# The next attention group's projections in pieces between the steps of the prompt attention, in one block

**Trace summary.** One profiled execution on the slowest core, in us unless ns is written; L12 is line 12 of the kernel. 1 busy time (PEld: TensorE's weight loads), 2 busy tenths in 40 slices (PEclk: granted clock), 3 DMA queues, 4 the chain that ended last, 5 costly groups with the idle time before them and its releaser, 6 DMA issues. The chain is left out here.

```text
span 3109.8 us, 63150 instructions
## 1 busy us (share of the span) xinstructions
PE 2763.6 (89%) x27386; PEld 2282.9 (73%) x27386; DVE 1177.9 (38%) x2663; ACT 1003.0 (32%) x2011; POOL 416.5 (13%) x366
## 2 busy tenths in 40 slices
PE   6779595789999999999986999986999999999695
PEld 3667474556666666666665888886999999999584
DVE  2110201437777777777775100023322222222423
ACT  2110201145555555555544101012333222333312
POOL 0000000011112111111110111010222122221010
PEclk9879596889999999999996999998999999999898
DMA  3211203210101001001001011020111111111011
GB/s 144 85 65 40 97 15 117 78 42 11 35 3 35 27 11 35 13 24 34 3 14 51 23 44 44 23 104 28 48 48 40 47 47 47 43 44 47 31 42 64
DMA packets 58930, 139.42 MB, mean 45 GB/s; under 512 B 5168, under 2 KB 37168, under 8 KB 53584
## 3 DMA queue, kind: packets, MB, share of 16 engines
q1 hardware_dynamic: 54672, 117.22, 11.0%
q10 hardware_dynamic: 4032, 18.88, 1.8%
HBM read 119.54 MB, written 16.54 MB: 44 GB/s over the span
## 5 line engine op out<-in xcount | busy, mean ns | idle before, releaser
L1564 PE MATMUL psum<-hT,rkv_w 128*64 128x256 f32 (+1 forms) x3072 | 412.8, 395 | 10.1 <-DMA rkv_w<-in_w_pair 8.8
L1564 PEld LDWEIGHTS psum<-hT,rkv_w 128*64 128x64 f32 x3072 | 213.0, 138 | 114.8 <-issue 30.5
L163 PE MATMUL psum<-ff_high,ff_w_high 128*128 128x352 f32 x768 | 247.7, 323 | 0.0
L163 PE MATMUL psum<-ff_low,ff_w_high 128*128 128x352 f32 x768 | 246.3, 321 | 0.0
L163 PE MATMUL psum<-ff_high,ff_w_low 128*128 128x352 f32 x768 | 246.1, 320 | 0.0
L1886 POOL TENSOR_TENSOR ff_w_low<-ff_raw,ff_w_high 128x1024 fp32r<-128x1024 f32 x64 | 153.7, 2401 | 615.2 <-ACT ff_w_high L1881 615.2
L2307 DVE TENSOR_TENSOR rwkv_out<-rwkv_out,psum 128x352 f32<-128x352 f32 x192 | 100.1, 521 | 254.6 <-PE psum L163 254.6
L163 PE MATMUL psum<-h_high,ff_w_high 128*128 128x352 f32 x576 | 185.8, 323 | 0.4 <-POOL ff_w_low L1886 0.4
L163 PE MATMUL psum<-h_high,ff_w_low 128*128 128x352 f32 x576 | 184.7, 321 | 0.0
L163 PE MATMUL psum<-h_low,ff_w_high 128*128 128x352 f32 x576 | 184.7, 321 | 0.0
L2303 DVE TENSOR_TENSOR ff_low<-ff_up,ff_high 128x352 fp32r<-128x352 f32 x96 | 57.7, 601 | 314.5 <-ACT ff_high L2287 314.5
(11 more groups left out here) (346 smaller groups left out, 5872.2 us busy)
## 6 DMA issues: line engine op xcount, KB each, us to landing
ff_raw<-in_w_ff SPq DMA_DIRECT2D x64, 512.0 KB, 3.5
rkv_w<-in_w_pair SPq DMA_DIRECT2D x24, 512.0 KB, 4.1
merge_w<-in_w_mix SPq DMA_DIRECT2D x8, 1152.0 KB, 6.3
rwkv_out<-in_kc ACTq DMA_DIRECT2D x4, 2048.0 KB, 13.3
ple_w<-in_w_ple SPq DMA_DIRECT2D x8, 640.0 KB, 3.9
rwkv_out<-in_xT SPq DMA_DIRECT2D x2, 2112.0 KB, 10.9
rwkv_out<-in_xT SPq DMA_DIRECT2D x1, 4224.0 KB, 14.7
out_yT<-y SPq DMA_DIRECT2D x8, 528.0 KB, 3.1
```

The source lines that it names most:

```text
L163: last = nc.tensor.matmul(acc[:, n, 0:TT], a[:, k, :], b[:, k, at], start=k == 0 and b is x_hi and a is w_hi, stop=k == kt - 1 and a is w_lo)
L1564: mm = nc.tensor.matmul(ahead[half[a], 0:width(v)], w3[:, k, n * P + a * C:n * P + a * C + C], hT[:, k, cols(v)], start=k == 0, stop=k == ...
```

**Starting point.**

- time, median of 3: 3109.93 us (3106.81 to 3111.95)
- profiled execution, its own time: 3111.63 us
- span in the profile: 3109.8 us
- TensorE matmul (PE) busy: 2763.6 us, 89%
- VectorE (DVE) busy: 1177.9 us, 38%
- ScalarE (ACT) busy: 1003.0 us, 32%
- mean granted TensorE clock: 0.934

**Computes.**

```python
h = rmsnorm(x, norm_mix)
z = h @ w_in                       # q, k, v of the groups are columns of z
q, k, v = z_q.reshape(gshape), z_k.reshape(gshape), z_v.reshape(gshape)
for gi in range(N_GROUPS):         # 3 groups, dilations 1, 4, 16
    d = DILATIONS[gi]
    n_back = WINDOWS[gi] // d
    qg, kg, vg = q[:, :, gi], k[:, :, gi], v[:, :, gi]
    o, l = dilated_attn_prompt(qg, kg, vg, d, n_back)                # prompt
    o, l = dilated_attn_sample(qg, kg, vg, kv_caches[gi], d, n_back) # new tokens
alpha = jax.nn.softmax(jnp.stack(lses, axis=2), axis=2)
attn = jnp.einsum('ntgh,ntghe->nthe', alpha, jnp.stack(outs, axis=2))
```

**Modification.** One block, `attention_groups`, takes the place of the nine. The first group's projections run ahead of everything as before. In each of the eight steps of a group's prompt attention TensorE also runs pieces of the next group's projections: one or two thirds of a q or k block (`query_piece`) into one PSUM bank, and one or two blocks of v (`value_piece`) into half of the bank that holds the step's output. ScalarE and VectorE evacuate each piece between their own parts of the step. There are two sets of q, k and v buffers, used in turn, and four stage buffers instead of two; ScalarE's exponentials of a step are no longer split around its copy. The loads move: weights for the next group are issued by SyncE when the old ones are used up, cached keys by ScalarE in the first step of a group. The second group's cached sample values have no buffer of their own any more: they load into the odd set of q, k, v and a small rest in `attention_ends`, where the first product with cached values waits for all of them.

```diff
+QK_TURNS = (1, 1, 2, 2, 2, 2, 1, 1)
+V_TURNS = (1, 1, 1, 1, 1, 1, 1, 2)
+ROWS = 4
+def attention_groups(nc, top, psum, hT, x_in, gain, cst_sb, wa, wb, ins, outs, qkv, vnew, K, att, ident, scratch, scores, arrive, wa_in, wb_in, tables_in, v_first, v_second):
...
+        stage = sb("stage", ROWS, STG)
+        ex, pt = sb("ex", 2, HPG, 2 * BL), sb("pt", HPG, 2, BL)
...
+        O, VA, QA = psum[:, 6, 0:AW], psum[:, 6, AW:2 * AW], psum[:, 7, 0:TT]
...
+        qk_at = lambda t: sum(QK_TURNS[:t])
+        v_at = lambda t: sum(V_TURNS[:t])
...
+                for dst, src, loaded in v_first:
+                    sp.dma_start(dst, src).then_inc(loaded, 16)
+                sp.wait_ge(full[0], 3)
+                sp.dma_start(wa[:, :], ins["w_qk"][1]).then_inc(wa_in, 16)
...
+                    if g < GROUPS - 1:
+                        sp.wait_ge(v_full[g], NB + 1)
+                        sp.dma_start(wb[:, :], ins["w_kv"][g + 1]).then_inc(wb_in, 16)
+                    else:
+                        for dst, src, loaded in v_second:
+                            sp.dma_start(dst, src).then_inc(loaded, 16)
...
+                        if g == 0 and qk_at(t) < 3 * NT <= qk_at(t + 1):
+                            sp.wait_ge(full[1], 3 * NT)
+                            sp.dma_start(wa[:, :], ins["w_qk"][2]).then_inc(wa_in, 16)
...
+                def query_piece(g, m):
+                    i, n = divmod(m, NT)
+                    if m:
+                        pe.wait_ge(evac[g], m)
+                    else:
+                        pe.wait_ge(wa_in, 16 * g + 16)
+                        pe.wait_ge(v_evac[0], NB)
+                        if g > 1:
+                            pe.wait_ge(up_done, g - 1)
+                    if m == 3 * NT:
+                        pe.wait_ge(wb_in, 16 * g + 16)
+                    for k in range(KT):
+                        last = nc.tensor.matmul(QA, weights(i)[:, k, :], hT[:, k, cols(n)], start=k == 0, stop=k == KT - 1)
+                    last.then_inc(full[g], 1)
+                def value_piece(g, b):
+                    if b:
+                        pe.wait_ge(v_evac[g], b)
+                    else:
+                        pe.wait_ge(wb_in, 16 * g + 16)
+                        pe.wait_ge(v_evac[g - 1], NB + 1)
+                    value_block(g, b, VA)
...
+                def sample_scores(g):
+                    tt = 1 if g == 0 else DS
+                    pe.wait_ge(k_in, 32 * g + 32)
+                    pe.wait_ge(k_new, 2 * g + 2)
+                    pe.wait_ge(q_up, 2 * g + 2)
+                    if g < GROUPS - 1:
+                        pe.wait_ge(evac[g + 1], 4 * NT)
+                    else:
+                        pe.wait_ge(up_done, g)
...
+                first_projection()
+                pe_s.begin(pe)
+                score_s.begin(pe)
+                for g in range(GROUPS):
+                    more = g < GROUPS - 1
+                    pe.wait_ge(evac[g], evacuated(g))
+                    pe.wait_ge(v_evac[g], NB + 1)
+                    for t in range(2):
+                        scoring(g, t)
+                    for t in range(NB):
+                        turned(g, t)
+                        if more:
+                            query_piece(g + 1, qk_at(t))
+                        if more:
+                            out_s.wait(pe, "o", at(g, t) - 1)
+                            value_piece(g + 1, v_at(t))
+                        if t + 2 < NB:
+                            scoring(g, t + 2)
+                        if more:
+                            for m in range(qk_at(t) + 1, qk_at(t + 1)):
+                                query_piece(g + 1, m)
+                            pe.wait_ge(v_evac[g + 1], v_at(t) + 1)
+                        values(g, t)
+                        if more:
+                            for b in range(v_at(t) + 1, v_at(t + 1)):
+                                out_s.wait(pe, "o", at(g, t))
+                                value_piece(g + 1, b)
+                    sample_scores(g)
...
+                def cached_keys(g):
+                    if g == 0:
+                        act.wait_ge(norm.normed, KT)
+                    else:
+                        act.wait_ge(up_full, g)
+                    for hp in range(2):
+                        act.dma_start(K[g][:, hp, :, :, 0:NCACHE], ins[f"kc{g}"][:, hp, :, :, :]).then_inc(k_in, 16)
+                def evacuate(g, m):
+                    i, n = divmod(m, NT)
+                    act.wait_ge(full[g], m + 1)
+                    if g == 2 and m == 0:
+                        act.wait_ge(kept[0], 32)
+                        act.wait_ge(k_new, 2)
+                    dst = qkv[g % 2][0 if i < 2 else 1][:, i % 2, cols(n)]
+                    nc.scalar.activation(dst, QA, ACT.Copy, scale=HD ** -0.5 if i < 2 else 1.0).then_inc(evac[g], 1)
...
+                for g in range(GROUPS):
+                    more = g < GROUPS - 1
+                    weights(g, 0)
+                    for t in range(NB):
+                        copied(g, t)
+                        if t == 0:
+                            cached_keys(g)
+                        if more:
+                            evacuate(g + 1, qk_at(t))
+                        if t + 1 < NB:
+                            weights(g, t + 1)
+                        if more:
+                            for m in range(qk_at(t) + 1, qk_at(t + 1)):
+                                evacuate(g + 1, m)
...
+                    for t in range(NB):
+                        if more:
+                            values_kept(g + 1, v_at(t))
+                        if t + 2 < NB:
+                            maxima(g, t + 2)
+                        if t == 4:
+                            sample_queries(g)
+                        output(g, t)
+                        if more:
+                            for b in range(v_at(t) + 1, v_at(t + 1)):
+                                values_kept(g + 1, b)
+                    vec.wait_ge(up_full, g + 1)
+                    nc.vector.tensor_tensor(scores[:, g, :], psum[:, 7, 0:SK], att("fresh")[:, g * SK:(g + 1) * SK], ALU.add).then_inc(up_done, 1)
...
-            pe.wait_ge(v_in, 32)
+            pe.wait_ge(v_in, 48)
...
-            v_held = [sb1(f"sample_v{g}", [P, DB, 1 if g == 0 else DS, AW]) for g in range(GROUPS - 1)]
+            v_held = sb1("sample_v0", [P, DB, 1, AW])
...
-                qT, kT, vtok = [c2q.enter_context(nc.sbuf_tensor(n, s, F32)) for n, s in (("qT", [P, 2, T]), ("kT", [P, 2, T]), ("vtok", [P, NB, AW]))]
+                qkv_even = c2q.enter_context(nc.sbuf_tensor("qkv0", [P, 4 * T + NB * AW], F32))
+                qkv = [parts(qkv_even[:, :]), parts(qkv_odd[:, :])]
+                v_mid = each(qkv_odd[:, 0:6 * DS * AW], 6)
+                v_rest = sb2("sample_v1", [P, 2, DS, AW])
+                V = [[v_held[:, b, :, :] for b in range(DB)], [*(v_mid[:, b, :, :] for b in range(6)), *(v_rest[:, b, :, :] for b in range(2))], [m[:, b, :, :] for m, of in v_late for b in range(of.stop - of.start)]]
...
-                for g in range(GROUPS):
-                    ahead = [(K[g][:, hp, :, :, 0:NCACHE], ins[f"kc{g}"][:, hp, :, :, :], k_in) for hp in range(2)]
-                    if g < GROUPS - 1:
-                        ahead += weights(g + 1)
-                    else:
-                        ahead += [(m, ins["vc2"][:, of, :, :], v2_in) for m, of in v_late[0:2]]
-                    values = [(v_held[g][:, :, :, :], ins[f"vc{g}"], v_in)] if g < GROUPS - 1 else []
-                    with ExitStack() as c3:
-                        norm = RmsNorm(nc, "mix", x_in, gain("norm_mix"), cst_sb, hT, psum, c3, ctx) if g == 0 else None
-                        attention_projection(nc, ctx, g, hT, wa, wb, wa_in, wb_in, att_loaded, psum, qT, kT, vtok, vnew, outs["k_all"][g], outs["v_all"][g], values, norm, (halves, tables_in))
-                    attention_prompt(nc, ctx, g, counts, psum, qT, kT, vtok, att, cst("ident"), scratch, ahead)
-                    sample_scores(nc, marks, g, psum, qT, kT, att, K[g], k_in, scores)
+                attention_groups(nc, ctx, psum, hT, x_in, gain("norm_mix"), cst_sb, wa, wb, ins, outs, qkv, vnew, K, att, cst("ident"), scratch, scores, (halves, tables_in), wa_in, wb_in, att_loaded,
+                                 [(v_held[:, :, :, :], ins["vc0"], v_in)], [(v_late[0][0], ins["vc2"][:, v_late[0][1], :, :], v2_in)])
                 attention_ends(nc, ctx, psum, cst("ident"), scratch, attn,
-                               [(lora_w, ins["w_lora"], lora_in), (v_late[2][0], ins["vc2"][:, v_late[2][1], :, :], v2_in), (shift0[:, :, :], ins["shift0"], shift_in), (outs["v_new"], vnew[:, :, :], v_stored)],
```

(164 more changed lines are left out.)

109 lines of the change are left out of this document (46 added, 63 removed).

**Effect.** Change in run time: -3.9%.

The new kernel takes 2985.65 us (2982.87 to 2987.55); the kernel before took 3108.37 us beside it. The ratio is 0.9605, 95% interval 0.9588 to 0.9621: 122.7 us faster. The forecast was 75 us faster.

A forecast was written before the change was run, and what follows sets the result against it. The prediction took TensorE to set the pace, through dense projections and a prompt-attention chain of short steps. About 95 us saved over the three groups, less about 20 us of new wait, gave -75 us: 3035 us, range 3010 to 3065.

The forecast's parts named there:

- The last group keeps its own chain: Last group's prompt attention: its chain stays; half of the load-issue wait and an edge save about 10 us.
- the prediction's chain: Prompt attention: short steps going TensorE, VectorE, ScalarE and back, with TensorE busy for 49.95 of the first one's 78 us.
- The pairs: First two groups' prompt attention with next projections: about 35 to 40 us saved in first, 45 to 50 in second.
- the two guesses of 8 us: First pair: estimates of about 8 us to fill the chain and 8 us of waits for single accumulators, within 143 us.
- the new wait: Before the second group's first product with cached values: values load behind the join's rows, about 20 us of TensorE wait.
- The bad case: Pairs' pieces stall engines at every turn: 5 to 6 us per piece, 21 pieces a pair; about 3130 us, chance 0.03.

**Why the gain was larger than forecast, and came from elsewhere.**

A pair is here a group's prompt attention with the next group's projections. The chain is one step's way through the engines, from its scores to its value products. A stage row is a buffer that holds a step's maxima and output until they are stored.

**The main cause of the outcome is the shorter chain of the prompt attention, not the projections that run in its gaps.** Four stage rows, maxima two steps ahead and unsplit exponentials, put alone into the kernel before, made it 73.3 us faster (3109.1 to 3035.9 us). One block instead of nine, with its moved loads, took it to 3011.3 us, 24.6 us more, net of a new wait of 16.1 us that the moved loads bring, and only the last 25.6 us, to 2985.7, come from running the pieces between the steps. The share depends on the order in which the parts are added, but not the ranking: in the one block the chain is worth 69.2 us without and 58.6 us with the pieces between, the pieces 36.2 us on the long chain and 25.6 on the short one.

**What the prediction failed in: it took the chain as given and let the pieces hide its waits.** It read 49.95 us of TensorE work in the 78 us of the first prompt attention and booked the rest, and the low clock, as what dense pieces would recover. The reading was right and the reason was wrong: the waits could be removed, and the same change removed them. The forecast is nearer to a kernel that leaves the chain as it was: with the pieces between the steps and the chain of before it took 3044.3 us, 62.2 us faster than the kernel before, where 75 were forecast. The other 58.6 us come with the shorter chain. With the short chain alone, the first prompt attention fell from 72.2 to 37.5 us and its clock rose from 0.62 to 0.89 with no piece in it. And where the chain was left long, pieces hid only part of it: with two stage rows and maxima one step ahead put back, the new kernel lost 31.1 us, 25.4 of them in the pairs. There the pieces did hide the landing of stores (VectorE waits for none), but not the late maxima: TensorE waited 1.9 to 3.3 us for the exponentials behind steps with one query piece. Another order of VectorE's work, with the maxima ahead of the copy of a value piece, was not tried and might hide more.

**"The last group keeps its own chain"** was the term that failed outright. It was given about 10 us and gained 32.6 (77.9 to 45.3), with a step of 4.00 us instead of 6.34. What it priced came about: of the 13.34 us in which TensorE waited behind ScalarE's issue of loads, 6.79 are left (2.11 and 4.68), and the 5.43 us at the edge before the sample scores are gone. The rest is the chain: alone, in the kernel before, it made the last prompt attention 19.3 us shorter. The step of before closed a ring through a store, which the prediction's chain (TensorE, VectorE, ScalarE and back) does not have: with two stage rows the next maxima had to wait until a store had landed, 29.0 us of VectorE's waits over the three groups, and four rows alone, in the kernel before, gave 28.6 us. The diff had `ROWS = 4` in its third line and the trace had the wait on the store in its list of waits; the prediction priced neither. The Trainium skill (DMA: Bandwidth & Descriptors, section "Anatomy of one DMA — SWDGE (gpsimd) path") gives a DMA on GpSimd's path a fixed cost of about 2 us, most of it the wait for the receipt of the write. The stores here, issued by SyncE, land 1.7 us after issue in the median, so the trace is of that size; how much of it is the receipt, no run here shows.

**The pairs were sized too high.** Forecast for the first pair were 143 us from first score to the end of its sample scores, of which 8 us to fill the chain and 8 us of waits for the single accumulators; it took 130.1, with TensorE busy for 125.4. The attention matmuls were 31.0 us, as estimated, and the projections 95.9 instead of 91.0 (these sums count the overlapping ends of neighbours twice); so the two guesses of 8 us, which no row carried, measured 4.7 together. Both pairs and their earlier start gained 107.6 us where about 85 were forecast. So of the 48.8 us by which the stages together passed the forecast (123.8 beside 75), 22.6 are the pairs', 22.6 the last group's and 3.6 the new wait's.

**The new wait was right in kind.** Forecast were 20 us of wait for the second group's cached values behind the join's rows; the trace has 16.34 us, and the stage is 16.4 us longer (57.3 to 73.7). No run took it away.

**The bad case did not come, and its sum was wrong.** It was that pieces stall the engines at every turn, and that 5 to 6 us for each of 21 pieces in a pair use up the gain of both pairs. Two pairs have 42 pieces, so the forecast gain of about 85 us would be gone at 2 us each. TensorE's waits for the evacuation of a value piece were 2.1 us in all, and none for that of a query piece shows in the trace.

**Not separated:** how much of the gain is shorter waits and how much is the higher clock that came with them; and, outside the one block, maxima two ahead from unsplit exponentials, which together gave 44.6 us there (3080.5 to 3035.9). In the one block with pieces between, two rows and maxima one step ahead cost 31.1 us, and splitting the exponentials around the copy 27.5 more (3016.8 to 3044.3; in that run ScalarE also evacuated a query piece ahead of the copy).

**What to carry to other kernels.**

Before work is moved into the gaps of a chain, ask what makes the gaps: follow one step around all engines until it closes, and look for buffers on the ring, a staging buffer that waits for its store above all. A chain that is shortened leaves less to fill, and work that stands behind a waiting instruction in an engine's program does not fill that wait. In a diff, price the small lines (a buffer count, an order of two calls) by the wait rows that they touch, also in the stages that the main idea leaves alone.

**What the runs showed of the hardware.**

Short waits can cost more than themselves through TensorE's clock. In the new kernel with two stage rows and maxima one step ahead the clock was 1.00 until a wait of 2.36 us; behind it eight turns took 1.97 us and the 16 matmuls of a third of k 6.69 us, at a granted clock of 0.68 over both. In the new kernel without the wait the same work takes 1.05 and 4.90 us, at 1.00. The Trainium skill (TensorE: Matmul & The Clock Gate, section "HAM oscillation — how this bites in real kernels") tells of matmul groups whose waits for DMA let the clock fall; here waits for ScalarE do the same, and the traces agree in that. Not every wait does it: in the new kernel 16 matmuls of a query piece take 4.90 us at 1.00 behind a wait of 2.27 us in the first group, and 6.59 us at 0.74 behind one of 1.24 us in the second. What decides, no run here tells.

Less expected: without waits the clock does not always come back. Two stretches of the kernel before with the short chain alone, by engine: the middle steps of the last group, then most of the first group's steps. Both groups begin at 0.50 to 0.51.

```profile
core 0: us, PE busy (x) PEld busy (x) DVE busy (x) ACT busy (x) POOL busy (x), PEclk, DMA share, GB/s
451.30:473.10 21.80, 21.80 (x110) 19.01 (x109) 10.47 (x17) 10.83 (x51) 0.00 (x0) 0.50 0.33 132
137.00:165.20 28.20, 25.73 (x209) 22.08 (x207) 16.00 (x19) 18.12 (x55) 0.00 (x0) 1.00 0.20 77
```

In the first TensorE is busy for all of 21.80 us and stays at 0.50, the level of 1.2 GHz; in the second, whose steps hold twice as many turns and value products and scores twice as wide, it has some idle time and runs at 1.00. The last group of the new kernel does the same, busy for 15.83 of 16.00 us at 0.50 (395 to 411 us). So the last group's steps are bound by TensorE at its lower level, and no run here tells why it stays there.
